# Gate and value inputs of the second layer: mixed on GpSimd, with the gate's first product inside the key units

### What does this kernel compute?

```python
xmix = xn[:, :, None, :] + (x_prev - xn)[:, :, None, :] * mu
xr, xw, xk, xv, xa, xg = [xmix[:, :, m] for m in range(6)]
r = xr @ w_r
k = xk @ w_k
v = xv @ w_v
...
a = sigmoid(a0 + (xa @ a1) @ a2)
g = sigmoid(xg @ g1) @ g2                   # g1: 1024 x 128
kk = (k * k_k).reshape(..., 16, 64)
kk = kk * rsqrt(max(sum(kk * kk, -1), 1e-24))
k = k * (1 + (a - 1) * k_a)
...
bonus = sum(heads(r) * heads(k) * r_k, -1) * heads(v)
```

### What does the change do?

The stage g1 is gone. GpSimd loads g1's weights as plain float32 and mixes the gate's input tiles, two at a time in turn; TensorE multiplies them (`gate_products`, two float32 matmuls a tile) behind the first six key units. GpSimd also mixes the value input, in two operations a tile. The four sums of a key tile go to four groups of 16 output rows (at rows 0, 32, 64, 96) of one PSUM bank, after one common wait. The last two key units run tile by tile, the second four tiles behind the first, and the value tiles are split meanwhile, ahead of the work on the last two key tiles. The factor of the scaled key moves from VectorE to ScalarE, and the spread products come earlier inside v, from the fourth unit on, two after a unit.

```diff
-        for name in ("r", "k", "g1", "v"):
...
+        for name in ("r", "k", "v"):
...
+        PAIR_LAG = 4
+        def last_pair(pe, name, between):
+            n = stages[name][0]
+            for q in range(KT + PAIR_LAG):
+                for s, k in ((0, q), (1, q - PAIR_LAG)):
...
+                    if 0 <= k < KT:
+                        mm = tile_products(pe, name, s, k)
+                        if k == KT - 1:
+                            mm.then_inc(mm_ok[s], 1)
+                        elif s == 1:
+                            mm.then_inc(x_free, 1)
+                between(q)
...
         def pe_k(pe):
-            for i, s, t, last in units_of("rw_k"):
-                unit_products(pe, "rw_k", i, s, x_ready("rw_k") if t == 0 else None, t == KT - 1)
+            for i, s, t, last in units_of("rw_k")[:KT - 2]:
+                unit_products(pe, "rw_k", i, s, x_ready("rw_k") if t == 0 else None)
...
                 else:
                     k_sums(pe, t - 1)
-            pe_stage(pe, "rw_g1", x_ready("rw_g1"), freed=True)
+                for j in g1_after[t]:
+                    gate_products(pe, j)
+            last_pair(pe, "rw_k", lambda q: k_sums(pe, KT - 3) if q == 6 else None)
             unit_products(pe, "rw_v", 0, 0, x_ready("rw_v"))
+            k_sums(pe, KT - 2)
+            unit_products(pe, "rw_v", 0, 1)
             k_sums(pe, KT - 1)
...
+        def gate_products(pe, j):
+            pe.wait_ge(*O1.dma.at("g12"))
+            pe.wait_ge(*O1.pool.at(f"gy{j}"))
+            for h in range(2):
+                mm = pe.matmul(ps[:, 6 + h, 0:TH], low2[j // 3][:, j % 3 * P:(j % 3 + 1) * P], gate_slots[j % 2][:, h, :],
+                               start=j == 0, stop=j == KT - 1)
+            mm.then_inc(*O1.pe.done(f"g1{j}"))
+        def mixed_on_pool(pool, slot, mu, k, done):
+            pool.tensor_scalar(slot, two(dx[:, k, :]), col("rw_mu", 8 * mu + k), None, ALU.mult).then_inc(
+                *O1.pool.done(f"{done}m"))
+            pool.wait_ge(*O1.pool.at(f"{done}m"))
+            pool.tensor_tensor(slot, slot, two(xn[:, k, :]), ALU.add).then_inc(*O1.pool.done(done))
+        def pool_k(pool):
...
+            pool.wait_ge(*O1.dve.at(f"rw_kl{KT - 1}"))
+            for j in range(KT):
+                if j >= 2:
+                    pool.wait_ge(*O1.pe.at(f"g1{j - 2}"))
+                mixed_on_pool(pool, gate_slots[j % 2], mixes["rw_g1"], j, f"gy{j}")
+            for k in range(KT):
+                if k < 3:
+                    pool.wait_ge(*O1.pe.at(f"g1{KT - 1}"))
+                else:
+                    pool.wait_ge(*O1.dve.at(f"rw_vl{k - 3}"))
+                mixed_on_pool(pool, slots_of("rw_v")[k % 3], mixes["rw_v"], k, f"rw_vy{k}")
...
         def k_sums(pe, t):
             pe.wait_ge(*O1.act.at(f"sq{t}"))
...
+            pe.wait_ge(*O1.dve.at(f"s{t}"))
+            for j, (src, h) in enumerate(((bufs(t)[0], 0), (bufs(t)[0], 1), (t2s, 0), (t2s, 1))):
+                mm = pe.matmul(ps[32 * j:32 * j + HC, 4, 0:TH], hsel[:, t, :], src[:, h * TH:(h + 1) * TH], start=t == 0,
                                stop=t == KT - 1)
...
+        g1_after = {0: (0,), 1: (1, 2), 2: (3,), 3: (4, 5), 4: (6,), 5: (7,)}
+        spread_after = {3: (0,), 4: (1, 2), 5: (3, 4), 6: (5, 6), 7: (7,)}
...
         def dve_k(dve):
...
+                key_product(dve, s, t)
+                key_tile(dve, t)
+            v_tiles(dve, range(4))
+            dve.wait_ge(mm_ok[0], used["rw_k"][0] + 4)
+            ahead(dve_rest, dve, "rw_k", 0, 3, True)
+            v_tiles(dve, range(4, KT))
+            key_product(dve, 0, KT - 2)
+            dve.wait_ge(mm_ok[1], used["rw_k"][1] + 4)
+            ahead(dve_rest, dve, "rw_k", 1, 3, True)
+            key_product(dve, 1, KT - 1)
+            key_tile(dve, KT - 2)
+            key_tile(dve, KT - 1)
...
```

More of the change, by code:

```diff
@@ L253, in trunk @@
         tail_stages(0)
-        for name in ("r", "k", "g1", "v"):
-            if name == "g1":
-                stage("rw_g1", 1, [(W("rw_g1", 0), 0, 0, 0, KT, X)])
-                continue
+        for name in ("r", "k", "v"):
             w = W(f"rw_w{name}", 0)
@@ L349, in unit_products @@
             mm.then_inc(mm_ok[s], 1)
+        PAIR_LAG = 4
[3 more added lines that the diff above has]
+                for s, k in ((0, q), (1, q - PAIR_LAG)):
+                    if k == 0:
+                        pe.wait_ge(head_ok[s], used[name][s] + n)
+                        pe.wait_ge(rest_ok[s], used[name][s] + n)
+                        pe.wait_ge(bank_free[s], used[name][s] + n - 1)
+                    if 0 <= k < KT:
[5 more added lines that the diff above has]
+                between(q)
         def pe_stage(pe, name, ready=None, freed=False, between=None):
@@ L1845, in pe_r @@
                             mm.then_inc(mm_ok[s], 1)
-            for u in range(2, KT):
-                unit_products(pe, "rw_r", u // 2, u % 2, low_rank(u), u == KT - 1)
+            for u in range(2, KT - 2):
+                unit_products(pe, "rw_r", u // 2, u % 2, low_rank(u))
+            last_pair(pe, "rw_r", lambda q: None)
         def tile_products(pe, name, s, k):
@@ L1975, in trunk @@
         mixes = {"rw_r": 0, "rw_k": 2, "rw_g1": 5, "rw_v": 3}
-        seq = ["rw_r", "rw_k", "rw_g1", "rw_v"]
+        seq = ["rw_r", "rw_k", "rw_v"]
         def slots_of(name):
@@ L2006, in act_x, with act_x_tile @@
         def act_x(act, name):
-            at = seq.index(name)
             for k in range(KT):
[L2009 to L2015, removed]
+                act_x_tile(act, name, k)
+        def act_x_tile(act, name, k):
+            if k < KT - 1:
+                act.wait_ge(x_free, (KT - 1) * (seq.index(name) - 1) + k + 1)
+            else:
+                for s in range(2):
+                    act.wait_ge(mm_ok[s], used[name][s])
+            act.wait_ge(*(v_mixed_by(k) if name == "rw_v" else O1.dve).at(f"{name}y{k}"))
+            act.activation(two(xh[:, k, :]), slots_of(name)[k % 3], ACT.Copy).then_inc(*O1.act.done(f"{name}h{k}"))
         def x_ready(name):
@@ L2032, in plain, with bufs, v_mixed_by, key_factor @@
             return run
+        late_bufs = [xn[:, k, :] for k in range(3)]
+        def bufs(t):
+            return (e1, t1, t2) if t < KT - 1 else late_bufs
+        def v_mixed_by(k):
+            return O1.pool
+        def key_factor(act, t):
+            if t == KT - 1:
+                act.wait_ge(*O1.dve.at(f"rw_vl{KT - 1}"))
+            elif t > 0:
+                act.wait_ge(*O1.act.at(f"k0{t - 1}"))
+            act.activation(bufs(t)[2], a_of(t), ACT.Identity, scale=col("rw_ka", t), bias=omka[:, t:t + 1]).then_inc(
+                *O1.act.done(f"f{t}"))
@@ new lines, in key_squares, with key_decays @@
+        def key_squares(act, t, s):
+            sq, raw_k, _ = bufs(t)
+            if 0 < t < KT - 1:
+                act.wait_ge(*O1.pe.at(f"nn{t - 1}"))
+            act.activation(two(sq), out2(s), ACT.Square, scale=col("rw_kk", t)).then_inc(*O1.act.done(f"sq{t}"))
+            if 0 < t < KT - 1:
+                act.wait_ge(*O1.dve.at(f"end{t - 1}"))
+            act.activation(two(raw_k), out2(s), ACT.Copy, scale=col("rw_kk", t)).then_inc(*O1.act.done(f"k{t}"))
+        def key_decays(act, t):
+            act.wait_ge(*O1.dve.at(f"mid{t if t else KT - 1}"))
+            if t == 0:
+                act.activation(wc[:, :, :, 0:NCP], wc[:, :, :, 0:NCP], ACT.Exp, scale=-DECAY).then_inc(*O1.act.done("halves"))
+            if t > 0:
+                act.wait_ge(*O1.dve.at(f"end{t - 1}"))
+            act.activation(e2, qrF[:, t, 1, :], ACT.Exp, scale=DECAY).then_inc(*O1.act.done(f"e2{t}"))
+            act.activation(qrF[:, t, 1, :], qrF[:, t, 1, :], ACT.Exp, scale=-DECAY)
+            act.activation(qrF[:, t, 0, :], qrF[:, t, 0, :], ACT.Exp, scale=-DECAY).then_inc(*O1.act.done(f"e{t}"))
@@ L2034, in act_k, with keys_out @@
+        def keys_out(act, t):
+            scaled_k = bufs(t)[2]
+            act.wait_ge(*O1.dve.at(f"be{t}"))
+            act.activation(keys_p(t, 0), by64(scaled_k[:, 0:TP]), ACT.Copy)
+            act.activation(keys_s(t, 0), scaled_k[:, TP:T], ACT.Copy).then_inc(*O1.act.done(f"k0{t}"))
         def act_k(act):
-            for i, s, t, last in units_of("rw_k"):
-                if t == KT - 1:
-                    act_x(act, "rw_g1")
+            key_factor(act, 0)
+            for i, s, t, last in units_of("rw_k")[:KT - 2]:
@@ L2038, in act_k @@
                 act.wait_ge(mm_ok[s], used["rw_k"][s] + i + 1)
                 ahead(act_head, act, "rw_k", s, i, last)
[L2040 to L2057, removed]
+                key_squares(act, t, s)
+                key_decays(act, t)
+                keys_out(act, t)
+                key_factor(act, t + 1)
+            for k in range(4):
+                act_x_tile(act, "rw_v", k)
@@ new lines, in act_k @@
+            act.wait_ge(mm_ok[0], used["rw_k"][0] + 4)
+            ahead(act_head, act, "rw_k", 0, 3, True)
```

(93 more changed lines are left out.)

### What did one profiled run look like?

The page is one execution under the profiler, slowest core; times in us unless marked ns, Lnnn a source line. Parts: engine busy times, 40 slices in busy tenths (PEclk is TensorE's granted clock), DMA queues, the critical chain, the costliest instruction groups (busy, mean ns, idle before and its releaser), DMA issues.

```text
span 1944.2 us, 43041 instructions
## 1 busy us (share of the span) xinstructions
PE 1780.6 (92%) x18633; PEld 1677.4 (86%) x18633; DVE 1027.1 (53%) x1486; ACT 768.8 (40%) x1027; POOL 142.0 (7%) x178
## 2 busy tenths in 40 slices
PE   7999878899999999989998877777799999999997
PEld 6999875899999999987886767765499999999997
DVE  4476765544433444455887546643834442444444
ACT  4353354354412223334455235542436541222343
POOL 1042550000000000300000000001110000000000
PEclk8999989899999999999999858887899999999999
DMA  4322241333332233420221200010043232233321
GB/s 128 87 66 55 55 110 31 98 109 88 101 93 65 86 90 91 116 67 23 76 66 55 67 3 4 4 26 24 12 114 109 86 103 82 71 89 94 93 66 58
DMA packets 235550, 139.05 MB, mean 72 GB/s; under 512 B 4688, under 2 KB 230352, under 8 KB 235408
## 3 DMA queue, kind: packets, MB, share of 16 engines
q1 hardware_dynamic: 227824, 117.25, 20.9%
q0 software_dynamic: 4704, 15.46, 3.2%
q10 hardware_dynamic: 2880, 4.21, 0.6%
HBM read 128.74 MB, written 8.16 MB: 70 GB/s over the span
## 4 chain that ended last, share of the span: by engine, by line
PE 79%; DVE 10%; ACT 5%; issue 3%; POOL 1%; DMA 1%; ACTq 0%; SPq 0%; DVEq 0%; POOLq 0%
PE ps L343 62%; PE ps L2312 2%; PE ps L2306 1%; PE ps L1601 1%; ACT w_head L307 1%; DVE w_rest L312 1%; PE ps L1835 1%; PE ps L2321 1%; POOL mix L957 1%; PE ps L1066 1%; PE ps L1853 1%; PE ps L1142 1%; DVE x_split L2003 1%; PE ps L1872 1%; PE ps L2588 1%
## 5 line engine op out<-in xcount | busy, mean ns | idle before, releaser
L343 PE MATMUL ps<-x_split,w_head 128*128 128x272 f32 (+1 forms) x5472 | 928.7, 292 | 32.2 <-DVE x_split L2003 10.5
L343 PEld LDWEIGHTS ps<-x_split,w_head 128*128 128x128 f32 x5472 | 786.2, 191 | 52.4 <-issue 34.8
L343 PE MATMUL ps<-x_split,w_rest 128*128 128x272 f32 (+2 forms) x2736 | 572.3, 291 | 0.0
L307 ACT ACTIVATE w_head<-w_raw 128x1024 fp32r<-128x1024 f32 (+1 forms) x206 | 228.2, 1108 | 593.6 <-PE ps L343 576.2
L343 PEld LDWEIGHTS ps<-x_split,w_rest 128*128 128x128 f32 x2736 | 434.2, 192 | 0.0
L312 DVE TENSOR_TENSOR w_rest<-w_raw,w_head 128x1024 fp32r<-128x1024 f32 (+1 forms) x206 | 268.5, 1303 | 183.8 <-ACT w_head L307 183.7
L343 PE MATMUL ps<-hidden_split,w_head 128*128 128x272 f32 x1408 | 233.2, 287 | 0.0
L343 PEld LDWEIGHTS ps<-hidden_split,w_head 128*128 128x128 f32 x1408 | 198.0, 188 | 0.0
L343 PE MATMUL ps<-hidden_split,w_rest 128*128 128x272 f32 x704 | 145.3, 287 | 0.0
L1432 DVE TENSOR_TENSOR hT<-hT,ps 128x544 f32<-128x544 f32 (+1 forms) x40 | 28.9, 721 | 161.1 <-PE ps L343 161.1
L343 PEld LDWEIGHTS ps<-hidden_split,w_rest 128*128 128x128 f32 x704 | 110.1, 188 | 0.0
(11 more groups left out here) (446 smaller groups left out, 2070.8 us busy)
## 6 DMA issues: line engine op xcount, KB each, us to landing
w_raw<-in_w_ffn_gate SPq DMA_DIRECT2D x44, 512.0 KB, 3.7
w_raw<-in_w_ffn_up SPq DMA_DIRECT2D x44, 512.0 KB, 3.7
w_raw<-in_w_ffn_down SPq DMA_DIRECT2D x32, 704.0 KB, 4.7
w_raw<-in_w_in_even SPq DMA_DIRECT2D x29, 512.0 KB, 3.8
w_raw<-in_w_ple_gate SPq DMA_DIRECT2D x16, 512.0 KB, 4.0
w_raw<-in_w_out_even SPq DMA_DIRECT2D x8, 512.0 KB, 4.1
w_raw<-in_rw_wr SPq DMA_DIRECT2D x8, 512.0 KB, 4.1
w_raw<-in_rw_wk SPq DMA_DIRECT2D x8, 512.0 KB, 4.0
```

The costliest lines, as they stand in the source:

```text
L307: act.activation(wh[:, s, 0:kt * P], raw[:, s, 0:kt * P], ACT.Copy).then_inc(head_ok[s], 1)
L343: mm = pe.matmul(ps[:, 2 * s + h, 0:half.stop - half.start], w[:, s, k * P:(k + 1) * P], x[:, k, half], start=first and k == 0, stop=k == ...
```

### How long did it take before?

| | us |
|---|---|
| time, median of 3 runs | 1944.78 (1941.71 to 1947.73) |
| span of the profiled execution | 1944.2 |
| TensorE busy | 1780.6 (92%) |
| VectorE busy | 1027.1 (53%) |
| ScalarE busy | 768.8 (40%) |
| GpSimd busy | 142.0 (7%) |
| TensorE busy in 963.4 to 1013.0 (key units) | 49.51 of 49.60 |
| TensorE and VectorE busy in 1021.1 to 1031.1 (gate) | 7.02 and 9.82 of 10.00 |
| TensorE and VectorE busy in 1031.1 to 1057.4 (gate to third value unit) | 19.97 and 23.34 of 26.30 |

### Faster or slower?

Slower: a run takes 0.7% more time than it did.

| | before | after |
|---|---|---|
| time, median, us | 1944.78 | 1958.62 (1955.46 to 1961.34) |
| span of the profiled execution, us | 1944.2 | 1956.8 |
| first key unit ends | 965.91 | 968.13 |
| seventh key unit starts | 1006.75 | 1014.76 |
| last value tile split | about 1047.4 | 1046.76 |

The ratio is 1.007 with an interval of 1.0053 to 1.0086: 0.7% slower, 13.8 us. The profile after shows the loss inside the stretch of the change, 11.0 us at the third value unit and 15.1 us at the end of the values; 2.5 us come back in the recurrence behind it. That part is not put down to the change: from the norms to the first product of the output stage the recurrence took between 279.9 and 286.3 us in the profiled executions of this document.

What follows compares the result with a forecast made beforehand. It took TensorE as full from the first key unit, then VectorE as setting the pace. A third value unit 3.4 us earlier less 2.1 us for spread products gave -1.3 us: 1943.5 us, range 1934 to 1953.

Steps and rivals of the forecast that it cites:

- the middle one of the sum: Between keys and values: GpSimd mixes eight value tiles from 1008 until 1030, the last split at 1035, before near 1046.5.
- the sum: Whole change: third value unit 3.4 us earlier, spread products 2.1 us back, together -1.3 us.
- The pair of the last key units starts at 1008: End of the key units: last pair starts at about 1008, against 1006.75 before; nothing gained there.
- The sums: Key tiles on TensorE: sums fall from 1.95 to about 0.6 us if the four groups run side by side.
- the gate products: Between six key units on TensorE: eight pairs of gate products, about 1.0 us a pair.
- 2.8 us a value tile, 3.5 us for VectorE's company, the last tile split at 1035: GpSimd's value mixing: eight tiles until 1030, 1.5 us for the split, 3.5 us because VectorE is in a key tile.
- A tail of 19 us behind the last tile: From the last value tile's split to the third value unit at 1054: two key tiles left, 19 us, before 10.7.
- Two spread products ahead of the last value unit cost 2.1 us: End of the values: two spread products of 1.05 us move ahead, VectorE's end behind unchanged, 2.1 us back.
- The way to the other side: Value mixing: GpSimd gets no turn beside VectorE, 4 us a tile instead of 2.8, end at 1953; slower: 0.20.

### Why was the prediction wrong?

The change made the kernel 13.8 us slower (1944.78 to 1958.62, ratio 1.0053 to 1.0086); forecast were 1943.5 and a range up to 1953. The step that failed is the middle one of the sum: GpSimd was to have mixed the eight value tiles in time for the last to be split at 1035, and it was split at 1046.8. The main cause of the loss is this mixing on GpSimd, which stands between the keys and the values: it took 30.0 us, 1015.2 to 1045.2, and TensorE stood idle for 20.3 us, 17.1 of them beside it. With the value tiles put back on VectorE, and nothing else, the kernel took 1947.06 us, level with the kernel before (ratio 1.0004, 0.9982 to 1.0027), and the last value tile was split at 1035.2 instead of 1046.8. The change puts two key tiles behind the value tiles, where one was left before, and the way from there to the third value unit grew from 10.0 to 21.6 us; it pays if the value tiles come that much earlier, and on GpSimd they came no earlier than before (1046.8 against 1047.4).

In the profile the norms are multiplied in 15.1 us later, where the sum had 1.3 us earlier. Of these 16.4 us the later start of the value tiles makes 7.2, their pace 4.1, the tail behind them 2.6 and the rest of the values 2.0; what is left is rounding in the sum.

Step by step:

- **"The pair of the last key units starts at 1008": wrong, 1014.8.** The sums were as forecast (0.65 us for 0.6), and so were the gate products (0.8 to 1.0 us a pair, but for the first). But I did not see that the change, in a part that the diff as shown leaves out, runs the last two r units as such a pair too: the seventh r unit then ended at 953.1 instead of 950.8, the next weights and the key inputs were split later, and the first key unit ended 2.2 us later. Nor did I see that the first gate tile can't be mixed before the last key tile is split. GpSimd began it at 966.95 and TensorE waited 3.84 us. With r's units one after the other and the gate tiles one place later, the pair started at 1009.4 and the third value unit 6.0 us earlier than with the change whole.
- **"2.8 us a value tile, 3.5 us for VectorE's company, the last tile split at 1035": wrong, 1046.8.** At its shortest, the tile cost 3.05 us. I had scaled an addition of 256 columns and taken the multiplication by a column scalar as equal; it is the dearer of the two (1.64 against 1.33 us). Beside VectorE the eight tiles lost another 5.6 us, for which the sum had 3.5: GpSimd's operations went up to 3.17 us, and VectorE's to 1.88 instead of 0.72. Start (7.2 us) and pace (4.1 us) together are the larger part of the 14.4 us by which the third value unit missed its place.
- **"A tail of 19 us behind the last tile": 21.6.** (Before it was 10.0 us from 1047.4, not 10.7 from 1046.5.) Missed was the order on VectorE: the seventh key unit is taken out of its bank only behind the last value tile, so the first value unit ran as a whole behind it, in part at the lower clock (0.50 granted), 8.74 us for 6.2, with VectorE waiting for the sums behind it, twice about 2.5 us. With the bank released after four tiles the tail was 17.6 us, and the third value unit came 3.3 us earlier.
- **"Two spread products ahead of the last value unit cost 2.1 us": the sign right, the size a little over, and a term missing.** From the third value unit to the norms it is 54.0 us for 49.9. The spread products ahead of the last value unit make 1.5 us of it, 6.8 for 5.3. The other 2.5 us, which the sum had at nothing, are the clock: TensorE had stood for 3.96 us, the granted clock was 0.50 from 1068.40 to 1072.00, and the third and fourth value unit took 14.93 us together instead of 12.4.
- **The way to the other side was named, but too weakly.** Slower was given a chance of 0.2: VectorE holds GpSimd up, a value tile takes 4 us, and the time is 1953. That was the right place, and a tile took 3.75 us. But of the 30.0 us 24.4 are GpSimd's own pace and only 5.6 the holding up, and the time went past 1953 because the late start and the longer tail stood in neither way.

The Trainium skill (SBUF — State Buffer, Who interferes with whom) says that a VectorE instruction with two SBUF inputs contends with a GpSimd instruction that reads SBUF, for an exclusive lock, while one with at most one SBUF input, outside the two-port modes, does not. The trace agrees in part: VectorE's product of SBUF and PSUM (`key_product`) stayed at 706 to 722 ns in all eight cases, five of them beside a GpSimd operation, and its product of two SBUF tiles went up to 1879 ns. But not every such meeting cost time: at 1042.98 VectorE's subtraction of two SBUF tiles took its 0.72 us inside a GpSimd multiplication that took its 1.64 us.

The Trainium skill (GPSIMD Engine Reference, Elementwise — side-by-side cycle accounting) gives an addition on GpSimd as 1.96 times VectorE's time at 2048 elements. At 544 the traces have 1.33 us, against 0.72 us for VectorE's subtraction of that shape, 1.85 times. No run here shows its figure at 2048.

### What carries over to other kernels?

Work moved to a slower engine is free only while nothing waits for it: before moving it, ask whether the stage behind can start without its last piece, and price the whole row at that engine's own rate for each operation. VectorE makes a value tile in one operation of 0.79 us, GpSimd in two that cost 3.05; beside the key units, where a tile was needed about every 6 us, TensorE waited for the first alone; in the chain between two stages it cost some 12 us (1958.62 against 1947.06). And where a later stage is to run behind a feed tile by tile, look for the release of its bank in the program order of the engine that reads it: here it stood behind the whole feed.

### What did the runs show of the hardware?

- On GpSimd a multiplication of 128x544 by a column scalar, with one tile read, took 1.64 us at its shortest, longer than the addition of two tiles of that shape (1.33 us).
- Where GpSimd and VectorE met, operations of both were often longer, though not all: a subtraction of 128x1024 on VectorE took 2.31 us instead of 1.22, a GpSimd multiplication beside it 3.17 instead of 1.64; even VectorE's copies of 8 columns went from 0.16 to 0.61 us and once to 1.36. A product of two SBUF tiles follows right behind these copies; whether the copy itself was held or that product, the trace does not show.
- Four sums into four groups of 16 output rows, each with an input of its own, took 0.65 us; one after the other they had taken 1.95.
